# Scores before turning: exchanging two calls in each step of the attention stages

**Profile.** How to read it: one execution, slowest core, us unless ns; L and a number is a source line. 1 busy time by engine, 2 the same in 40 slices (tenths; PEclk the granted TensorE clock), 3 DMA queues, 4 the chain that set the end, 5 groups by cost and what they waited for, 6 DMA issues and landing times. The chain is left out here.

```text
span 2540.9 us, 39687 instructions
## 1 busy us (share of the span) xinstructions
PE 2284.9 (90%) x12695; PEld 1590.8 (63%) x12696; DVE 1870.1 (74%) x3378; ACT 1397.3 (55%) x1764; POOL 356.4 (14%) x254
## 2 busy tenths in 40 slices
PE   6996888888888967999999999999999999999993
PEld 4665555455555854677666667677677666667662
DVE  3334666677876666889887778899889887778883
ACT  3331444465654124676765656767677665557662
POOL 1110000000002201112121112121212212111211
PEclk9998999899998978999999999999999999999996
DMA  3001000000003524889878778889888777877974
GB/s 137 25 17 40 6 5 5 17 1 1 1 1 107 214 90 155 301 345 339 307 268 301 281 254 323 329 296 365 304 321 328 296 283 258 294 257 291 335 282 161
DMA packets 109749, 504.27 MB, mean 198 GB/s; under 512 B 12035, under 2 KB 21438, under 8 KB 75902
## 3 DMA queue, kind: packets, MB, share of 16 engines
q1 hardware_dynamic: 91358, 451.26, 46.4%
q0 software_dynamic: 16032, 43.92, 7.3%
q10 hardware_dynamic: 2304, 8.39, 0.8%
HBM read 467.22 MB, written 36.31 MB: 198 GB/s over the span
## 5 line engine op out<-in xcount | busy, mean ns | idle before, releaser
L1994 DVE TENSOR_TENSOR e_lo<-raw,e_hi 128x2048 fp32r<-128x2048 f32 x396 | 903.5, 2288 | 222.9 <-ACT e_hi L1915 221.7
L1915 ACT CAST e_hi<-raw 128x2048 fp32r<-128x2048 f32 x396 | 753.9, 1908 | 291.5 <-PE e_pU L1791 139.6
L1784 PE MATMUL e_pU<-e_hi,e_xhi 128*128 128x512 f32 x1056 | 314.3, 420 | 0.5 <-issue 0.4
L1784 PE MATMUL e_pU<-e_hi,e_xlo 128*128 128x512 f32 x1056 | 288.5, 395 | 0.0
L1791 PE MATMUL e_pU<-e_lo,e_xhi 128*128 128x512 f32 x1056 | 285.0, 392 | 0.0
L1784 PEld LDWEIGHTS e_pU<-e_hi,e_xhi 128*128 128x128 f32 x1056 | 186.5, 191 | 113.4 <-issue 65.0
L1784 PEld LDWEIGHTS e_pU<-e_hi,e_xlo 128*128 128x128 f32 x1056 | 202.0, 191 | 45.8
L1791 PEld LDWEIGHTS e_pU<-e_lo,e_xhi 128*128 128x128 f32 x1056 | 200.1, 189 | 43.2
L1727 POOL DMA_INDIRECT acc<-e_y,e_idx x33 | 62.5, 1894 | 913.9 <-ACT e_y L1938 913.9
L1784 PE MATMUL e_pD<-e_hi,e_hhi 128*128 128x512 f32 x528 | 159.0, 423 | 1.5 <-DVE e_hlo L2000 1.5
L1784 PE MATMUL e_pD<-e_hi,e_hlo 128*128 128x512 f32 x528 | 143.4, 393 | 0.0
(11 more groups left out here) (378 smaller groups left out, 3724.0 us busy)
## 6 DMA issues: line engine op xcount, KB each, us to landing
raw<-in_moe_w SPq DMA_DIRECT2D x396, 1024.0 KB, 7.8
x_t<-in_x SPq DMA_DIRECT2D x8, 512.0 KB, 3.4
raw<-in_w_out SPq DMA_DIRECT2D x8, 512.0 KB, 5.8
r_x<-in_x SPq DMA_DIRECT2D x8, 512.0 KB, 4.7
acc<-r_h ACTq DMA_DIRECT2D x8, 512.0 KB, 5.3
hn<-r_hn ACTq DMA_DIRECT2D x8, 512.0 KB, 4.4
f_h<-acc SPq DMA_DIRECT2D x8, 512.0 KB, 8.1
out<-f_o SPq DMA_DIRECT2D x8, 512.0 KB, 4.2
```

What stands on the lines that cost most here:

```text
L1784: last = T.matmul(bank(out, b), a[:, k, :], hi[sl][:, c0 + 512 * b:c0 + 512 * b + 512], start=first and a is a_hi and (k, c0) == steps[0], ...
L1915: nc.scalar.copy(hi[sl][:], raw[r][:]).then_inc(hi_ready, 1)
L1994: V.tensor_tensor(lo[sl][:], raw[r][:], hi[sl][:].bitcast(F32), ALU.subtract).then_inc(lo_ready, 1)
```

**Old kernel.**

| | us |
|---|---|
| median of 3 runs | 2552.51 (2546.48 to 2555.53) |
| profiled execution, its own time | 2542.66 |
| its span | 2540.9 |
| TensorE (PE) busy | 2284.9 (90%) |
| VectorE (DVE) busy | 1870.1 (74%) |
| ScalarE (ACT) busy | 1397.3 (55%) |
| latent attention, about | 270 to 501 |
| sparse attention, about | 501 to 793 |

**Task.**

```python
# latent attention (8 heads), in blocks of 128 queries
s = jnp.einsum('bqhd,bkhd->bhqk', qb, k).astype(jnp.float32) * scale
p = masked_softmax(s, k_pos[None, :] <= q_pos[:, None])
o = jnp.einsum('bhqk,bkhd->bqhd', p.astype(v.dtype), v)
...
# sparse attention (8 heads): a compressed, a selected and a window branch, each
s_win = jnp.einsum('bqghd,bkgd->bghqk', qb, kwb).astype(jnp.float32) * scale
p_win = masked_softmax(s_win, w_mask)
o_win = jnp.einsum('bghqk,bkgd->bqghd', p_win.astype(vwb.dtype), vwb)
...
o = gates[..., 0:1] * o_cmp + gates[..., 1:2] * o_sel + gates[..., 2:3] * o_win
```

**Change tried.** In each step of the loop that issues TensorE's attention work, the scores of unit s are issued before the turning of unit s-4, and not after it. The values still come last. The programs of ScalarE and VectorE, the buffers, the semaphores and the counts that are waited for stay as they are.

```diff
     def tensor(self, pe, it):
         for s in range(self.U + LAG + 1):
+            if s < self.U:
+                self.scores(pe, it, s)
             if LAG <= s < self.U + LAG:
                 self.turn(pe, it, s - LAG)
-            if s < self.U:
-                self.scores(pe, it, s)
 
             for g, (n, *_) in enumerate(self.groups):
                 if n == s - LAG - 1:
                     self.values(pe, it, g)
```

**After the run.** New time over old: 1.0967, so slower.

The kernel became slower: 2795.65 us (median of 4 runs, 2788.19 to 2803.96) against 2554.02 us (4 runs) beside it. The ratio is 1.0967, with a 95% interval of 1.0937 to 1.0996; 242 us were lost.

A forecast was written before the change was run, and what follows sets the result against it. The prediction took TensorE, busy 85% and 88% of the two attention stages, with VectorE also full in window units, then a one-step ring after the change. +135, +50 and +25 us gave +210: 2762, forecast as 2760 us, range 2665 to 2860.

The forecast's parts named there:

- The ring through ScalarE: Attention steps: exponential, scores, turning, copy, exponential follow one another without overlap; a window unit takes 3.75 us against 2.15.
- That a step without a ScalarE bank escapes: Stage of 128 units: the 28 of 128 steps whose unit has no ScalarE bank lose nothing.
- The size in the sparse stage: Stage of 128 units: 100 steps lose 1.35 us each on average, small units less, +135 us.
- The size in the latent stage: Stage of 64 units: about 8 of 16 per iteration lose about 1.5 us each, 32 in all, +50 us.
- The clock: Both attention stages: TensorE at about 60% busy may be granted a lower clock, an estimated +25 us.
- The way to the other side: Attention stages: buffers absorb the later turning, scores stop waiting behind it; about 20 us return, 2533 us; faster 0.02.

**Why the prediction was right in its cause and short in its clock.**

**The main cause.** The change puts turning s-4 behind scores s, while ScalarE still copies the turned bank of s-4 ahead of the exponential of s-1, and VectorE ahead of the maximum of s. The next scores need that exponential. So the engines take turns where they had overlapped: a step of a window unit went from 2.15 to 3.63 us, and to 5.09 us where TensorE's clock was halved. With the scores still ahead of the turning, but both copies moved behind the exponential and the maximum, the kernel took 2545.58 us against 2549.65 before (ratio 0.999, 0.9972 to 1.0007): all of the 242 us was in those waits and in what they did to the clock.

**The ring through ScalarE: held.** The prediction closed it from durations of the kernel before (scores 1.15, turning 0.6, copy 0.6, exponential 1.2, hand-overs 0.2: 3.75 us), and 3.63 was measured. What stands behind a wait waits too: in the changed kernel a maximum was taken from 900.58 us on, for 0.94 us, and its exponential started only at 903.67, behind the copy that had waited for the turning until 903.18. The Trainium skill has this order for ScalarE and VectorE (PSUM — Partial Sum Buffer, section "Engine vs sequencer instructions": their queues are strict FIFO), and the trace agrees.

**That a step without a ScalarE bank escapes: held at full clock.** The prediction let the 28 of 128 steps go free in which the turned unit has no bank that ScalarE copies. In the changed kernel two such steps took 0.93 and 1.71 us between the starts of their scores (723.47 to 724.40 and 727.32 to 729.03), against 1.06 and 1.71 before; the step between them, with such a bank, took 2.92 against 1.77. At half clock such steps were longer too (1.7 us for one that took 1.0 before).

**A second ring, which the prediction did not name.** With ScalarE's copy alone moved behind the exponential the kernel still took 2618.63 us, 69 us over before. This ring of two steps goes scores, turning, VectorE's copy, scaling, maximum, exponential, scores, 5.51 us for two steps of a window unit. In the changed kernel two steps of the first ring take 7.26 us, so the second one should be hidden there. No run moved VectorE's copy alone, so that rests on this comparison.

**The size in the sparse stage: near.** 135 us were forecast for the ring. With TensorE's wait in each step filled by four products that nobody reads, so that the granted clock was 0.97, the stage was 128 us longer than before. Some of these products stood outside the waits, for at least 13 us, so the ring by itself cost 115 us or less (an estimate).

**The size in the latent stage: somewhat short.** 50 us were forecast for the ring, and 67 were measured, ring and clock together. The runs do not part the two.

**The clock: the term that was mis-sized.** The prediction had 25 us for both stages. The unread products brought 57 us back for the kernel (2795.65 to 2739.08), and the sparse stage, where the granted clock had fallen from 0.98 to 0.72, became 55 us shorter although it had more work; without the price of that work the clock's share there is about 68 us. A window step costs 3.63 us where the clock is granted in full and 5.09 us where it is halved, 40% more, since the scores (1.18 and 2.18 us) and the turning of the first bank (0.72 and 1.19 us) are links of the ring. The sum was 2760 us; 2795.65 was measured, inside the range of 2665 to 2860. With 55 and 67 in place of 25 and 50, and 128 in place of 135, the sum is 2552.5 + 128 + 67 + 55 = 2802.5; it lies above the median because the stages were cut in single profiled executions. By the estimates of 115 and 68 us the ring was taken 20 us too high and the clock 43 us too low, so part of the sum's closeness is errors that cancel.

**The way to the other side: half of it was true.** The prediction named that the turning merely falls one step later and the five buffers absorb it, and that ScalarE's copy must not stand ahead of the exponential for this. The buffers do absorb it, but both copies have to move, and then nothing is won: 2545.58 us is the time of before, not 2533. A gain came from elsewhere. With scores ahead of the turning of the unit three back, TensorE has its old sequence of scores and turnings, but the values stand one scores call earlier, and the kernel took 2529.53 us (ratio 0.9933, 0.9909 to 0.9957). The next scores then fill what TensorE had waited for after the values. The two stages were 6.3 and 13.6 us shorter than before, 20 us over 24 groups of values, or 0.8 us each, where one scores call of a window unit takes about 1.2 us.

**What to carry to other kernels.**

An exchange of two calls on one engine is judged by the order on the other engines: write the calls of one step for each engine side by side, and look for a cycle in which something late (here the copy of a unit four back) stands ahead of something that the first engine needs next. If a producer is moved back by one place, its consumers have to move back too, all of them, or the producer has to take a unit that is one step fresher, which gives back the old interleaving. And where a ring makes TensorE wait in each step, price it at half clock as well as at full.

**What the runs showed of the hardware.**

TensorE fell to half clock without any long idle stretch. In the sparse stage of the changed kernel it was busy 352.73 of 489 us, its longest wait for ScalarE was 2.1 us, and the granted clock was 0.72 on average, going back and forth between full and half (1.00 at 901.3 to 904.9, 0.50 at 905.6 to 909.6). In the kernel before, it was busy 256.75 of 292 us there, with waits for ScalarE of at most 1.1 us, and the clock was 0.98. With about 1 us of each wait filled it was 0.97. The Trainium skill describes such a case in another kernel (TensorE: Matmul & The Clock Gate, section "A second HAM failure mode: psum-queue depth-cycling"): short idle times between groups of products, often enough, make the clock go back and forth. This trace agrees. In this ring of waits the halved clock costs 40% per step (5.09 against 3.63 us).
